# A transformer block on eight cores: second modulation as short matmuls, cast weights in long runs, scores issued in fours

### Which function is being tuned?

```python
mod_x = silu(c) @ mod_w + mod_b                        # 6 vectors of 1024 for each sequence
sh1, sc1, g1, sh2, sc2, g2 = split(mod_x, 6)
hc = modulate(rms_norm(ctx), csh1, csc1)               # context keys and values
h = modulate(rms_norm(x), sh1, sc1)                    # needs the first two vectors
q, k, v, pooling, gates = h @ w_in
attn = window_attention(q, k, v, kc, vc, sink)         # +-128 tokens and 256 context keys
mix = (sig(ga) * (attn @ w_attn_proj) + sig(gp) * (pool(pooling) @ w_pool_proj)) @ w_out
x = x + g1 * mix                                       # needs the other four vectors from here on
out = x + g2 * swiglu(modulate(rms_norm(x), sh2, sc2))
```

### What was edited?

Three things change. (1) The four vectors of the second modulation were 32 row products on VectorE, from float32 rows loaded in units 16 to 31 and behind them. They become 16 blocks of 16 matmuls of two columns, from bfloat16 blocks that cast loads bring into three buffers, placed among the fillings of units 1 to 4. The vector `c_rep` and its activation go. (2) The weights that are cast on the way are laid out on the host so that a partition's data is one run; the ring of branch weights has eight places instead of six; context, halo, second chunk and query weights are issued on earlier conditions. (3) In units of the later chunks score steps 0 and 1, and 2 and 3, are issued as four matmuls with one signal behind the fourth, and then two exponentials.

```diff
-    mod2d = din("mod2", [32, 128, D])
-    wkvd = din("w_kv", [8, 128, 512])
-    wqd = din("w_q", [2, 8, 128, 512])
...
-    c1wd = din("w_c1", [8, 3, 128, 1024])
...
+    mod2d = din("mod2", [16, 128, 2048])
+    wkvd = din("w_kv", [128, 4096])
+    wqd = din("w_q", [2, 128, 4096])
...
+    c1wd = din("w_c1", [8, 128, 3072])
...
-    w_up = din("w_up_p", [22, 2, 128, 1024])
...
+    w_up = din("w_up_p", [22, 128, 2048])
...
     dma("pool", cmt[:], cmat, ("cmt",), "cmt")
-    dma("pool", wkv[:], kview(wkvd), ("wkv",), "wkv")
+    dma("pool", flat(wkv[:]), wkvd, ("wkv",), "wkv")
     T.op("dve", lambda e: e.memset(ones[:], 1.0), writes=[("ones",)])
...
         kv_block(fb)
-    dma("sp", xst["c"][:], ctxd.rearrange("p (k n) -> p k n", k=8), ("xstc", "x"), "xstc", after=[("modab", 3)])
-    load_x(4, "h", ("modab", 5))
-    load_x(1, "b", ("modab", 5))
-    dma("pool", wq[0][:], kview(wqd[0]), ("wq0",), "wq0", after=[("modab", 5)])
-    dma("pool", wq[1][:], kview(wqd[1]), ("wq1",), "wq1", after=[("xsth", "x")])
+    dma("sp", xst["c"][:], ctxd.rearrange("p (k n) -> p k n", k=8), ("xstc", "x"), "xstc")
+    load_x(4, "h")
+    load_x(1, "b")
+    dma("pool", flat(wq[0][:]), wqd[0], ("wq0",), "wq0", after=[("modab", 1)])
+    dma("pool", flat(wq[1][:]), wqd[1], ("wq1",), "wq1", after=[("xsth", "x")])
     make_rope(4)
...
 
-        def s_pair(ki, kind, kbk):
+        def s_mm(ki, last):
+            kind, kbk = kbs[ki]
             sp = bctr["s"] % 2
...
             slots.append(pslot)
-            pk = ("pT%d" % pslot,)
-            mi = None
-            if ki == 0:
-                mi = 0 if n == 0 else 1
-            elif ki == 2:
-                mi = 3 if n == 15 else 2
             for hf in range(2):
...
                     ps[2 * sp + hf], lhsT=lhs, rhs=qc[rows, 4 * jj:4 * jj + 4, q0:q0 + 128], start=True, stop=True),
-                    reads=[lk] + [("qT%d" % (n // 4), 4 * jj + r, n % 4) for r in range(4)], writes=[PS(2 * sp + hf)], inc=(hf == 1), cost=0.18)
+                    reads=[lk] + [("qT%d" % (n // 4), 4 * jj + r, n % 4) for r in range(4)], writes=[PS(2 * sp + hf)],
+                    inc=(last and hf == 1), cost=0.14)
+            return sp, pslot
+
+        def s_exp(ki, sp, pslot):
+            pk = ("pT%d" % pslot,)
+            mi = None
+            if ki == 0:
+                mi = 0 if n == 0 else 1
+            elif ki == 2:
+                mi = 3 if n == 15 else 2
             T.op("act", lambda e: e.activation(out=pT[pslot][:].rearrange("p a b -> p (a b)"), in_=psall[:, sp * 1024:(sp + 1) * 1024],
...
 
-        return (n, jj, kbs, slots), [(lambda ki=ki, kd=kd, kk=kk: s_pair(ki, kd, kk)) for ki, (kd, kk) in enumerate(kbs)]
+        def scores(*kis):
+            got = [(ki,) + s_mm(ki, ki == kis[-1]) for ki in kis]
+            for g in got:
+                s_exp(*g)
+
+        steps = ((0,), (1,), (2,), (3,), (4,)) if n < 4 else ((0, 1), (), (), (2, 3), (4,))
+        return (n, jj, kbs, slots), [(lambda ks=ks: scores(*ks) if ks else None) for ks in steps]
 
...
         cc, j, p = rseq[r]
-        t = T.tile(kb(157.75 + 2 * ((r + 4) % 6)), [128, 8, 128], BF16, "rg%d" % r)
-        dma("pool", t[:].rearrange("p k n -> p (k n)"), c1wd[j, p], ("rg%d" % r,), "rg%d" % (r % 6))
+        t = T.tile(kb(157.75 + 2 * ((r + 4) % 8)), [128, 8, 128], BF16, "rg%d" % r)
+        dma("pool", t[:].rearrange("p k n -> p (k n)"), c1wd[j][:, 1024 * p:1024 * (p + 1)], ("rg%d" % r,), "rg%d" % (r % 8))
         ring[(cc, j, p)] = (t, "rg%d" % r)
...
         cwr[j] = T.tile(kb(113.75 + 6 * (j - 2)), [128, 3, 8, 128], BF16, "cw%d" % j)
-        dma("pool", cwr[j][:].rearrange("p a k n -> p a (k n)"), kview(c1wd[j]), ("cw%d" % j,), "cw%d" % j)
+        dma("pool", cwr[j][:].rearrange("p a k n -> p (a k n)"), c1wd[j], ("cw%d" % j,), "cw%d" % j)
 
...
 
-    dots_n = [0]
-
-    def dot(i):
-        u = dots_n[0] % len(stg)
-        dots_n[0] += 1
-        sg, sgk = stg[u], ("stg%d" % u,)
-        dma("sp", sg[:], mod2d[i], sgk, "stg%d" % u)
-        T.op("dve", lambda e: e.scalar_tensor_tensor(out=sg[:], in0=sg[:], scalar=0.5, in1=crep[:], op0=ALU.mult, op1=ALU.mult,
-                                                     accum_out=dotc[:, i // 8, i % 8:i % 8 + 1]),
-             reads=[sgk, ("crep",)], writes=[sgk, ("dotc", i)], cost=1.35)
+    m2t = []
+    MO = (149.75, 153.75, 63.25)
+
+    def m2_load(i):
+        if i >= 16:
+            return
+        u = i % 3
+        if len(m2t) == u:
+            m2t.append(T.tile(kb(MO[u]), [128, 8, 2, 128], BF16, "m2w%d" % u))
+        dma("pool", m2t[u][:].rearrange("p a b c -> p (a b c)"), mod2d[i], ("m2w%d" % u,), "m2w%d" % u)
+
+    def m2_block(i):
+        u, b = i % 3, fbank()
+        for w in range(2):
+            for k in range(8):
+                T.op("pe", lambda e, w=w, k=k: e.matmul(ps[b][:, 2 * w:2 * w + 2], lhsT=m2t[u][:, k, w, :], rhs=csil[:, k, :],
+                                                        start=(k == 0), stop=(k == 7)),
+                     reads=[("m2w%d" % u,), ("csil",)], writes=[PS(b)], inc=(w == 1 and k == 7), cost=0.036)
+        dv = dotc[:].rearrange("p a b -> p (a b)")[:, 2 * i:2 * i + 2]
+        T.op("dve", lambda e: e.tensor_tensor(out=dv, in0=ps[b][:, 0:4].rearrange("p (w v) -> p w v", w=2)[:, :, 0],
+                                              in1=modb[:, 16 + 2 * i:18 + 2 * i], op=ALU.add),
+             reads=[PS(b), ("fcon",)], writes=[("dotc", 2 * i), ("dotc", 2 * i + 1)], cost=0.2)
+        m2_load(i + 3)
 
     def dot_fin(kind):
-        bs = modb[:, 16 + 8 * kind:24 + 8 * kind]
         dk = [("dotc", kind * 8 + i) for i in range(8)]
...
         if kind == 2:
-            T.op("dve", lambda e: e.scalar_tensor_tensor(out=v, in0=v, scalar=1.0, in1=bs, op0=ALU.add, op1=ALU.add),
-                 reads=dk + [("fcon",)], writes=dk)
-            T.op("dve", lambda e: e.tensor_tensor(out=v, in0=v, in1=n2g, op=ALU.mult), reads=dk + [("fcon",)], writes=dk)
+            T.op("dve", lambda e: e.scalar_tensor_tensor(out=v, in0=v, scalar=1.0, in1=n2g, op0=ALU.add, op1=ALU.mult),
+                 reads=dk + [("fcon",)], writes=dk, cost=0.2)
         else:
-            T.op("dve", lambda e: e.tensor_tensor(out=v, in0=v, in1=bs, op=ALU.add), reads=dk + [("fcon",)], writes=dk)
-            if kind == 0:
-                T.op("dve", lambda e: e.tensor_scalar(out=v, in0=v, scalar1=0.5, scalar2=None, op0=ALU.mult), reads=dk, writes=dk)
+            T.op("dve", lambda e: e.tensor_scalar(out=v, in0=v, scalar1=0.5, scalar2=None, op0=ALU.mult), reads=dk, writes=dk, cost=0.2)
 
...
     def rings():
-        for _ in range(6):
+        for _ in range(8):
             ring_load()
 
+    M2 = [(lambda i=i: m2_block(i)) for i in range(16)]
     fill = {}
-    fill[0] = [F(nh)] + B(nh) + KVH[:2] + [F(n1)] + B(n1) + KV1
-    fill[1] = [KVH[2], Q(0, 4), lambda: (load_x(2, "a"), load_d()), Q(0, 5), Q(0, 6), Q(0, 7)]
-    fill[2] = [F(n2)] + B(n2) + [R(2), wps_load, comp_load] + QS[1][0:2] + KV2[:2]
-    fill[3] = KV2[2:] + QS[1][2:4] + [f3] + B3
-    fill[4] = QS[1][4:8] + [qk_tail, two, R(3)] + [lambda: [halo(c) for c in range(4)]]
-    fill[5] = CP + KV3
+    fill[0] = [lambda: (m2_load(0), m2_load(1))] + [F(nh)] + B(nh) + KVH[:2] + [F(n1)] + B(n1) + KV1 + [lambda: m2_load(2)]
+    fill[1] = [KVH[2], Q(0, 4), lambda: (load_x(2, "a"), load_d()), Q(0, 5), M2[0], Q(0, 6), M2[1], Q(0, 7), M2[2]]
+    fill[2] = [F(n2)] + B(n2) + [R(2), M2[3], wps_load, comp_load, QS[1][0], M2[4], QS[1][1], M2[5]] + KV2[:2]
+    fill[3] = KV2[2:] + [M2[6], QS[1][2], M2[7], QS[1][3], M2[8], f3, M2[9], B3[0], M2[10], B3[1], M2[11]]
+    fill[4] = [QS[1][4], M2[12], QS[1][5], M2[13], QS[1][6], M2[14], QS[1][7], M2[15]] + [qk_tail, two, R(3)] + \
+        [lambda: [halo(c) for c in range(4)]]
+    fill[5] = [lambda: (dot_fin(0), dot_fin(2))] + CP + KV3
     fill[6] = [qk_tail, PP(0, 0), PP(1, 0), rings]
...
                 c1_load(j)
-            stg += [T.tile(kb(193.75 + 4 * i), [128, D], F32, "stg%d" % (i + 1)) for i in range(3)]
-        if ui == 16:
-            stg = [T.tile(kb(169.75), [128, D], F32, "stg0")]
-            crep = T.tile(kb(189.75), [128, D], F32, "crep")
-            dma("sp", crep[:], crepd, ("crep",), "crep")
-            T.op("act", lambda e: e.activation(out=stg[0][:], in_=crep[:], func=AF.Tanh, scale=0.5), reads=[("crep",)], writes=[("stg0",)],
-                 cost=1.06, tab="th")
-            T.op("dve", lambda e: e.scalar_tensor_tensor(out=crep[:], in0=stg[0][:], scalar=1.0, in1=crep[:], op0=ALU.add, op1=ALU.mult),
-                 reads=[("crep",), ("stg0",)], writes=[("crep",)], cost=1.3)
         st, s = b_scores(*units[ui]) if ui < 32 else (None, [noop] * 5)
...
         T.bias = 0
-        if 16 <= ui < 24:
-            dot(2 * ui - 32)
-            dot(2 * ui - 31)
-        if 24 <= ui < 32:
-            for d in range(16 + 3 * (ui - 24) // 2, 16 + 3 * (ui - 23) // 2):
-                dot(d)
         prev = st
...
```

(76 more changed lines are left out.)

### What does the profiler show before the change?

The page is one execution under the profiler, slowest core; times in us unless marked ns, Lnnn a source line. Parts: engine busy times, 40 slices in busy tenths (PEclk is TensorE's granted clock), DMA queues, the critical chain, the costliest instruction groups (busy, mean ns, idle before and its releaser), DMA issues.

```text
span 1101.4 us, 14944 instructions; the slowest of 8 cores (1088.9 to 1101.4 us)
## 1 busy us (share of the span) xinstructions
PE 1001.7 (91%) x6062; PEld 466.4 (42%) x6062; DVE 537.6 (49%) x964; ACT 477.8 (43%) x637; POOL 222.4 (20%) x232
## 2 busy tenths in 40 slices
PE   1427878999999899799999999999999999999998
PEld 0213434444444444344544444444444444444443
DVE  3246887756656777669325652223421124311244
ACT  3436787858887778656225681110011110011100
POOL 1113232465434455511221000000000000000000
PEclk9968889899999999999999999999999999999999
DMA  9894400152456665994685007221042220022034
GB/s 243 252 237 56 106 11 1 21 77 47 69 89 138 133 149 117 216 195 136 114 306 96 1 1 118 39 38 26 1 77 39 38 38 12 1 39 39 1 134 172
DMA packets 38597, 99.70 MB, mean 91 GB/s; under 512 B 2944, under 2 KB 7936, under 8 KB 36224
## 3 DMA queue, kind: packets, MB, share of 16 engines
q0 software_dynamic: 25760, 45.32, 26.6%
q1 hardware_dynamic: 12768, 53.42, 14.5%
HBM read 135.66 MB, written 8.39 MB: 131 GB/s over the span
## 4 chain that ended last, share of the span: by engine, by line
PE 76%; DMA 12%; DVE 5%; ACT 5%; issue 1%; POOL 1%; SPq 0%; POOLq 0%; DVEq 0%
PE psall L1256 28%; PE psall L1270 14%; PE psall L978 14%; PE psall L1191 5%; PE psall L591 4%; DMA wkv<-w_kv 4%; DMA stg<-mod 3%; DMA wq<-w_q 3%; DMA rg<-w_c 2%; PE psall L784 2%; PE psall L814 2%; ACT pT L787 2%; PE psall L871 1%; DVE stg L1029 1%; PE psall L720 1%
## 5 line engine op out<-in xcount | busy, mean ns | idle before, releaser
L1256 PE MATMUL psall<-h2T,wu 128*128 128x512 bf16 x1408 | 304.5, 379 | 0.0
L1256 PEld LDWEIGHTS psall<-h2T,wu 128*128 128x128 bf16 x1408 | 137.8, 98 | 166.1
L1259 ACT ACTIVATE sil<-psall 128x512 f32<-128x512 f32 x88 | 52.4, 597 | 340.2 <-PE psall L1256 340.2
L1260 DVE TENSOR_TENSOR actT<-psall,sil 128x512 bf16<-128x512 f32 x88 | 60.9, 692 | 236.8 <-PE psall L1256 235.5
L787 ACT ACTIVATE pT<-psall 128x1024 bf16<-128x1024 f32 x160 | 160.0, 1023 | 23.3 <-PE psall L784 20.4
L1270 PE MATMUL psall<-actT,wd 128*128 128x512 bf16 x704 | 152.4, 379 | 0.0
L1273 DVE SCALAR_TENSOR_TENSOR xacc<-psall,dotc,xacc 128x512 f32<-128x512 f32 x96 | 72.1, 751 | 80.0 <-PE psall L1270 80.0
L1270 PEld LDWEIGHTS psall<-actT,wd 128*128 128x128 bf16 x704 | 68.9, 98 | 83.0
L978 PE MATMUL psall<-hT,rg 128*128 128x512 bf16 x320 | 77.5, 386 | 7.3 <-DMA rg<-w_c 5.6
L366 POOL DMA_DIRECT2D wu<-w_up_p x22 | 15.9, 721 | 287.9 <-PE psall L1256 266.6
L792 DVE TENSOR_TENSOR pT<-pT,cmt 128x1024 bf16<-128x1024 bf16 x64 | 62.0, 970 | 16.1 <-ACT pT L787 16.1
(11 more groups left out here) (177 smaller groups left out, 1289.1 us busy)
## 6 DMA issues: line engine op xcount, KB each, us to landing
stg<-mod SPq DMA_DIRECT2D x32, 512.0 KB, 4.9
rg<-w_c POOLq DMA_DIRECT2D x60, 256.0 KB, 4.4
wu<-w_up_p POOLq DMA_DIRECT2D x22, 512.0 KB, 5.3
m1f<-mod SPq DMA_DIRECT2D x8, 1024.0 KB, 28.4
xacc<-xT SPq DMA_DIRECT2D x4, 2048.0 KB, 9.9
out<-xacc SPq DMA_DIRECT2D x32, 256.0 KB, 2.3
cw<-w_c POOLq DMA_DIRECT2D x6, 768.0 KB, 22.7
xsta<-xT SPq DMA_DIRECT2D x2, 2048.0 KB, 16.0
```

The costliest lines, as they stand in the source:

```text
L1256: T.op("pe", lambda e, k=k, ab=ab: e.matmul(ps[bs + ab], lhsT=wu[us][:, ab, k, :], rhs=h2T[:, k, cc * 512:(cc + 1) * 512], start=(k == 0), ...
L1260: T.op("dve", lambda e: e.tensor_tensor(out=actT[:, fi, cc * 512:(cc + 1) * 512], in0=ps[bs + 1], in1=sil[si][:], op=ALU.mult), reads=[PS( ...
```

### What were the times without the change?

| quantity | before |
|---|---|
| time, median of three executions | 1106.52 us (1105.94 to 1230.19) |
| the profiled execution: its own time, span of its slowest core | 1103.03 us, 1101.4 us |
| TensorE busy | 1001.7 us, 91% of the span |
| VectorE, ScalarE, GpSimd busy | 537.6 us, 477.8 us, 222.4 us |
| cast transfers (GpSimd's queue) | 25760 packets, 45.32 MB written, 26.6% of 16 engines' span |
| plain transfers | 12768 packets, 53.42 MB, 14.5% of 16 engines' span |
| TensorE's longest waits | `wkv` 16.9 us, `wq` 16.3 us, squares of the first norm 16.3 us |
| TensorE busy in 240 to 320 us | 79.79 us of 80 us |
| TensorE busy in 320 to 440 us | 113.62 us of 120 us (38.13 + 18.83 + 17.36 + 20.00 + 19.30) |
| TensorE busy in 480 to 600 us | 119.79 us of 120 us |

### Did it help?

Faster: a run takes 1.6% less time than it did.

The changed kernel took 1088.59 us (median of four executions, 1085.78 to 1090.85) against 1106.45 us before, a ratio of 0.9839 with a 95% interval of 0.981 to 0.9868: about 18 us faster. A second measurement, with its own runs of the kernel before, gave 0.9869 (0.9843 to 0.9894). Executions over 1.5% above the fastest of their kernel, such as the one of 1230 us before, fell in a slower state of the chip and are left out of all ratios. The profiled execution took 1088.51 us, with a span of 1086.9 us on its slowest core.

A forecast was written before the change was run, and what follows sets the result against it. Bounds: transfers in the first 80 us, and TensorE, nearly gapless, from about 240 us. The terms -18 + 5 - 6 - 3 - 3 = -25 us led from 1106.5 to about 1081 us, range 1066 to 1097.

The forecast's parts named there:

- the front: First 80 us: wkv gets a fair share, wq0 lands near 58 to 62 us; gain put at 18 us.
- the second modulation: Moved from VectorE to 256 short TensorE matmuls, costing 6 to 9 us, partly in idle time; charged 5 us.
- the late stretch: From 440 to 480 us, idle 7.3 us while ring weights wait; should be filled, gaining 6 us.
- the fours: Score matmuls issued in fours instead of pairs; 48 fours may save 0.07 us each, 3 us.
- small gaps: TensorE's small gaps from 320 to 440 us; expected to give about 3 us.
- The way to a slower kernel that I named: First chunk's attention stalled over 2.5 us a block by modulation blocks, PSUM banks, in-order loads; about 1130 us, slower 0.03.

The follow-up runs named there:

- both front edits alone: Long runs for all cast weights plus earlier issue of context, halo, second chunk and wq0, on the kernel before; 1088.36 us, ratio 0.9868.

### Why was the prediction right in sum and wrong in two terms?

The prediction was 1081 us (1066 to 1097); 1088.6 us was measured. The main cause of the gain is the layout of the cast weights: with long runs alone, and nothing else of the change, the kernel took 1087.4 us, ratio 0.9861. That the rest adds nothing to it is the balance of two things that I had not weighed rightly: the second modulation off VectorE, with the larger ring of branch weights, gains 10 us, and the score matmuls issued in fours, as they were scheduled, lose 10 us. That the sum came within the range is in part luck. Term by term, predicted and measured: the front -18 and -15.8 us (1104.1 to 1088.4 us with both front edits alone), the second modulation with the late stretch -4 and -9.8 us, the fours -3 and +10.0 us. A miss of 13 us one way was partly made up for by one of 6 us the other way.

The front. I put 18 us on query weights (`wq`) that land between 58 and 62 us instead of 79 us and so let the first query projection start. It did start 17.6 us sooner, at 62.5 us, but not because the weights landed then. Their first half was issued at 31.5 us on the profiled core and took 15.0 us (two halves; ns, first and last issue; us to landing):

```profile
L365 POOL DMA_DIRECT2D wq<-w_q x2: 591/591/591, 31.5 to 66.4; - x2
DMA to landing us min/median/max: 10.6/12.8/15.0
```

As the mean of the cores it landed at 46.4 us, against 80.1 us before, and TensorE waited for it no longer (16.3 us before, on the profiled core). The start of the projection is now set by what stands ahead of it: the last block of the first modulation matrix lands at 51.3 us on the profiled core, the key and value products of the first chunk follow until 57.8 us, then norms. That this comes out where I had the weights land is luck; the size of the step was right, its mechanism only as far as the weights left the path. Two more points of the step were off. First, I named the late landing of the key and value weights `wkv` beside that of `wq`, since both stood on the chain. `wkv` now lands 19.2 us after its issue instead of 40.3 us, but the products that use it end no sooner, as two rows show, before and changed (ns shortest/median/longest, first and last start in us):

```profile
L523 PE MATMUL psall<-wkv,hT x32: 271/273/421, 43.4 to 56.2; 128*128 128x256 bf16 x32
```

```profile
L522 PE MATMUL psall<-wkv,hT x32: 421/421/421, 31.3 to 57.3; 128*128 128x256 bf16 x32
```

They follow the first modulation matrix either way: behind the wait for `wkv` on the chain stood another that ends as late. With long runs alone they do end 3 us sooner, and the query projection, at 63.2 us, starts no sooner for it. The gain is in `wq`. Second, the earlier issue of `wq`, to which I gave part of the gain, is worth nothing beside the long runs (1088.4 us with both edits of the front alone, 1087.4 us with the long runs alone): it lets `wq` land at 46.4 instead of 58.3 us, where nothing waits for it, and the last block of the first modulation matrix at 52.1 instead of 45.8 us (means of the cores). Without the long runs it is worth 0.5%: in short runs the weights issued at 26.7 us needed 45.9 us to land, beside the long runs of the first modulation matrix and x. The Trainium skill states in "DMA: Bandwidth & Descriptors", section "Queues, rings and completion order", that an engine takes turns between its queues packet by packet. That a queue of small packets would then get a small share fits these times, but no trace here shows the turns themselves. The cast queue's mean packet went from 1.76 KB (45.32 MB in 25760 packets) to 3.27 KB (53.71 MB in 16416), over the whole kernel.

Of the 17.6 us, 14.3 us were left at the first scores. I had carried the whole front gain through to the end; that is the first mis-sized term, 18 us against the 15.8 us that the two front edits alone took off.

The second modulation on TensorE. I charged 5 us in the first chunk. Its 256 matmuls were busy for 8.6 us there, and with them the branch projections started 3.5 us later (at 218.7 us, without the fours) than in a kernel with the same front and the products still on VectorE (215.2 us). Right in kind, and at most 3.5 us in size: on one core compared, about 3 us of score and value matmuls stand ahead of that start that the other kernel does behind it, so a part of the 3.5 us is another order of the same work.

The late stretch. I expected 6 us from the ring and 3 us from small gaps, 9 us together. With the fours taken out of the changed kernel this came: the stage from the branch projections to the output projection took 332.9 us, against 344.5 us in the kernel that has only the two edits of the front, and TensorE's waits of several kinds, 12.8 us in all by their sum on the slowest core, fell to 1.9 us, the pauses in issue left out. So the stage is 11.6 us shorter, or near the 9 us without the 3 us of work named above; the 9.8 us of both terms together do not depend on that order. The split was off: the wait for the ring was 5.6 us on the slowest core before, but 0.7 to 6.0 us over the eight, 3.1 us in the mean, and with the two front edits 0 to 3.2 us. The larger part of what ended were waits for VectorE; how much the ring and how much the freed VectorE gave, no run tells.

The fours. Here the step failed: "issued in fours, 48 fours may save 0.07 us each, 3 us". I priced the matmuls and not what follows them. Without the fours the changed kernel took 1078.5 us, 10.0 us less than with them, and nearly the whole difference is one wait: 11.0 us in seven places, where the value matmuls of a unit's second head wait for VectorE to normalise the first head. With the fours the scheduler puts a mask product between VectorE's sum of the denominators and its normalisation (on one core 18 times in 52 behind 200 us, against twice without the fours), and beside GpSimd's products it takes up to 3.41 us instead of 0.69 us. Why it goes there is argued and not shown: two exponentials right behind a four would make it ready just then. When the masks were made to follow the normalisation and the fours were kept, the wait fell to 1.4 us and the kernel took 1075.2 us, 13.4 us less than the changed kernel measured beside it. So the fours as such are not slow: their stage is then 2.4 us shorter than without them (330.5 against 332.9 us), near the 3 us predicted, though the two ratios (0.9756 and 0.9779) have intervals that overlap.

The way to a slower kernel that I named, modulation blocks that stall the first chunk's attention by 2.5 us each, did not come: TensorE waited 3.6 us in all for their weights on the profiled core.

### What carries over to other kernels?

A transfer of short runs beside others of long runs can be slow, and an earlier issue need not mend that: 1 MB of query weights took 45.9 us so, issued early, and 15 us in long runs. Lengthen the runs first. A transfer on the chain is worth only the time until the next thing that holds the same consumer: ask what lands next. Where matmuls are regrouped, look at what their readers make ready, and when: a low-urgency product that slips into a short VectorE sequence that frees a PSUM bank can cost more than the regrouping saves.

### What did the runs show of the hardware?

The mask product, a VectorE product with two SBUF inputs, is held up by GpSimd's products. It has 128x1024 elements in bfloat16 and a median of 0.69 us. In the trace of the changed kernel it was once issued at 273.62 us, while GpSimd ran three products one behind the other until 275.42 + 1.05 = 276.47 us, and it ended at 273.62 + 3.41 = 277.03 us, 0.56 us behind the last of them. This is no single case: over the eight cores 159 of the 512 mask products took over 1 us, and each of them ended 0.55 to 0.56 us behind the end of a GpSimd instruction, while the 224 beside which GpSimd ran nothing took at most 0.70 us. So in this case the mask waited not for one GpSimd product but for a row of three. The Trainium skill says in "GPSIMD Engine Reference", section "1. Specifications", that GpSimd shares its SBUF interfaces with VectorE and that they contend where a VectorE instruction has two SBUF inputs; this trace agrees, with 2.7 us as the price of one case.
